# Two transformer blocks on one core: where the last modulation rows are read

### What does this kernel compute?

```python
mods = silu(c) @ ada_w[layer] + ada_b[layer]          # 6 x 1024
sh1, sc1, g1, sh2, sc2, g2 = split(mods, 6)
h = rms_norm(x, norm_g[0]) * (1 + sc1) + sh1
x = x + g1 * (mixer(h) @ w_out)
h = rms_norm(x, norm_g[1]) * (1 + sc2) + sh2
x = x + g2 * feed_forward(h)
```

### Which lines change?

Layer 2 reads three rows instead of two in its last six up-projection pairs, and six instead of eight before each of its three additions. The last sixteen rows and their biases move from the start of the third mixer to its output projection: six, five and five before the three additions, then the biases. Of these, four are requested ahead of the output projection's weights, and the rest behind them. In both first layers the requests in the down-projection stand three units earlier in the queue.

```diff
-        ADA_TURNS = [[24] + [2] * FC + [8, 8, 8, 0], [0] + [2] * FC + [8, 8, 8, 0]]
+        ADA_TURNS = [[24] + [2] * FC + [8, 8, 8, 0], [0] + [2] * 16 + [3] * 6 + [6, 6, 6, 0]]
...
-        ADA_FOX = EARLY - 16 - sum(map(sum, ADA_TURNS))
+        assert EARLY - 16 - sum(map(sum, ADA_TURNS)) == 16
...
-                    elif at >= U_UP + 10 and (at - U_UP) % 5 == 1:
+                    elif at - U_UP in (8, 13, 18):
                         load_ada(next(turns))
...
                 load_unit(io["stream_fox"][k], B_FOX + k)
-                if k >= RING - 1:
-                    load_ada(2)
+                if k in (U_FOX - DC - 1, U_FOX - 1):
+                    load_ada(4 if k < U_FOX - 1 else EARLY)
...
-            do_ada(ADA_FOX)
-            mods(3, 0, 6)
             seq(V.memset(vF, 0.0), "vF_zero")
...
             attention(("attF",), fox_units(), F0)
-            residual(5, ("foxout",), 2, 2)
+            residual(5, ("foxout",), 2, 2, (6, 5, 5, 0), lambda: mods(3, 0, 6))
             experts(0)
```

### What did one profiled run look like?

How to read it: one execution, slowest core, us unless ns; L and a number is a source line. 1 busy time by engine, 2 the same in 40 slices (tenths; PEclk the granted TensorE clock), 3 DMA queues, 4 the chain that set the end, 5 groups by cost and what they waited for, 6 DMA issues and landing times.

```text
span 2515.5 us, 45757 instructions
## 1 busy us (share of the span) xinstructions
PE 2433.3 (97%) x17188; PEld 2286.2 (91%) x17188; DVE 1623.8 (65%) x3768; ACT 848.1 (34%) x2205; POOL 287.6 (11%) x378
## 2 busy tenths in 40 slices
PE   5989999999999999999999999999999999999999
PEld 4878889888888978999999999988899999999998
DVE  6785664673665552795887883334639958878634
ACT  2542120344211112323665540022622246655300
POOL 0020110011010001010111111100300101111111
PEclk8999999999999999999999999989999999999999
DMA  9337888422887852599999999963037989999997
GB/s 368 111 121 297 305 281 325 161 68 93 319 304 285 322 187 85 186 414 361 391 405 384 406 405 414 392 213 123 18 107 278 415 329 410 408 375 413 407 414 295
DMA packets 172064, 729.14 MB, mean 290 GB/s; under 512 B 19216, under 2 KB 19728, under 8 KB 146960
## 3 DMA queue, kind: packets, MB, share of 16 engines
q1 hardware_dynamic: 143568, 523.86, 55.8%
q0 software_dynamic: 27648, 201.34, 19.7%
q10 hardware_dynamic: 704, 2.10, 0.4%
HBM read 724.07 MB, written 1.05 MB: 288 GB/s over the span
## 4 chain that ended last, share of the span: by engine, by line
PE 85%; DMA 6%; DVE 5%; ACT 2%; issue 1%; SPq 0%; DVEq 0%; ACTq 0%
PE banks L732 37%; PE lev L1103 22%; PE banks L1049 20%; DMA ring<-in_peer_u 3%; PE lev L732 2%; DMA extra<-in_ada 2%; DMA arena<-in_ada 1%; PE banks L1030 1%; PE lev L1030 1%; DVE arena L1754 1%; DVE arena L1922 1%; ACT arena L1363 0%; PE lev L873 0%; ACT arena L1337 0%; DVE arena L1838 0%
## 5 line engine op out<-in xcount | busy, mean ns | idle before, releaser
L732 PE MATMUL banks<-hT,ring 128*128 128x256 f32 (+1 forms) x3024 | 632.7, 371 | 22.4 <-ACT hT L1281 22.2
L732 PEld LDWEIGHTS banks<-hT,ring 128*128 128x128 f32 x3024 | 554.5, 192 | 97.5 <-issue 21.5
L1049 PE MATMUL banks<-hT,ring 128*128 128x160 f32 x4096 | 579.2, 301 | 3.0 <-DMA ring<-in_peer_u 2.9
L1103 PE MATMUL lev<-arena,ring 128*128 x4096 | 576.5, 301 | 0.0
L1049 PEld LDWEIGHTS banks<-hT,ring 128*128 128x128 f32 x4096 | 559.2, 190 | 4.6 <-DMA ring<-in_peer_u 2.1
L1103 PEld LDWEIGHTS lev<-arena,ring 128*128 128x128 f32 x4096 | 558.9, 190 | 0.0
L1725 POOL DMA_INDIRECT arena<-in_peer_rows,keysb x192 | 183.9, 958 | 1138.6 <-DVE consts L2132 680.7
L732 PE MATMUL banks<-arena,ring 128*128 128x256 f32 (+2 forms) x1648 | 284.7, 334 | 5.9 <-issue 4.6
L732 PEld LDWEIGHTS banks<-arena,ring 128*128 128x128 f32 x1648 | 258.7, 192 | 30.7 <-issue 4.9
L2179 DVE SCALAR_TENSOR_TENSOR extra<-consts,chT 128x192 bf16<-128x192 f32 x640 | 223.9, 410 | 17.8 <-ACT arena L1410 17.7
L2144 DVE CUSTOM_DVE_ANT_0 arena<-arena 128x1024 f32<-128x1024 f32 x64 | 78.2, 1222 | 165.7 <-DMA arena<-in_peer_rows,keysb 165.7
(11 more groups left out here) (280 smaller groups left out, 2303.8 us busy)
## 6 DMA issues: line engine op xcount, KB each, us to landing
ring<-in_peer_u SPq DMA_DIRECT2D x256, 512.0 KB
ring<-in_peer_v SPq DMA_DIRECT2D x256, 512.0 KB
ring<-in_stream_first SPq DMA_DIRECT2D x192, 512.0 KB
arena<-in_ada SPq DMA_DIRECT2D x104, 512.0 KB, 5.2
extra<-in_ada SPq DMA_DIRECT2D x88, 512.0 KB, 5.2
ring<-in_stream_nsa SPq DMA_DIRECT2D x45, 512.0 KB
ring<-in_stream_fox SPq DMA_DIRECT2D x41, 512.0 KB
arena<-in_peer_rows,keysb POOLq DMA_INDIRECT x192
```

The source lines that it names most:

```text
L732: ins = nc.tensor.matmul(o, lhsT, rhs, start=start, stop=stop, **kw)
L1049: ins = nc.tensor.matmul(banks[k // 2 % 4][:, (k % 2) * ND:(k % 2 + 1) * ND], ring[:, u % RING, c], hT[:, c, NS:T], start=c == 0, stop=c = ...
L1103: ins = nc.tensor.matmul(lev[c // 4][:, (c % 4) * T + NS:(c % 4 + 1) * T], ring[:, u % RING, c], a[:, bass.ds(g, 1), k], start=False, stop ...
```

### How fast was the old version?

| | |
|---|---|
| measured, median of 3 | 2516.19 us |
| the profiled execution | 2517.34 us |
| its span | 2515.5 us |
| TensorE busy | 2433.3 us (97%) |
| VectorE busy | 1623.8 us (65%) |
| ScalarE busy | 848.1 us (34%) |
| mean granted TensorE clock | 0.989 |
| HBM traffic | 288 GB/s over the span |

### Did it help?

About level: a run takes 0.15% less time than it did.

The changed kernel takes 2512.16 us (median of 19 runs, 2508.61 to 2515.09), the one before 2516.23 us (median of 19 beside them): 4.1 us or 0.16% less. The ratio is 0.9985, with a 95% interval of 0.9978 to 0.9991, which is 2.3 to 5.5 us. The forecast was 2511.4 us, and 0.47 for a change within 0.2%. The profiled execution of the changed kernel took 2515.09 us, the longest of its runs, and that of the kernel before 2517.34 us; the two profiles lie 2.3 us apart, less than the medians.

The account below looks back on a forecast made before the run. The prediction took TensorE, 97% busy, to bound the kernel, so only its idle or slow stretches could give time. Its terms summed as 2516.2 - 7.3 + 2.5 = 2511.4 us, range 2507.5 to 2515.5.

Parts of the forecast that it names:

- The gain in the projection: Third mixer's projection: waits 3.22 + 1.30, slow products about 2, slow clock about 1, less half a microsecond; estimated 7 us.
- The two waits: Third mixer's projection: TensorE waits 3.22 us for the forget gate's bank and 1.30 us for ScalarE; both counted as gain.
- The half microsecond kept for a remaining wait on ScalarE: Third mixer's projection: less than half a microsecond taken off the gain for ScalarE's remaining copy.
- Why the forget gate was late: Third mixer's projection: VectorE reads sixteen modulation rows first, each waiting for its transfer, the last at 893.31.
- The loss in the output projection: Output projection: sixteen rows and additions take 28 to 29 us, third addition ends 2 to 6 us later; 2.5 us lost.
- the slack: Output projection: 1 to 2 us between the third addition's end and TensorE wanting its squares.
- That the transfers and not VectorE's passes fill that stretch: Output projection: VectorE has room, but twelve rows are requested as slots come free; sixteen need 25 us.
- The six rows beside the second layer's up-projection: Up-projection: they stay hidden, as VectorE idled 2.3 us of each 6.9 us pair and a row takes 1.3.
- the strongest way to a slower kernel: Up-projection: weight queue stalls 1 to 2 us in six pairs, output projection loses 5; 2522 us; slower 0.07.
- The earlier requests in the down-projections: Down-projections: they gain at most half a microsecond.

### Why was the prediction right, with its loss mis-sized?

The forecast was 2511.4 us, in a range of 2507.5 to 2515.5; the measured time is 2512.16 us, 4.1 us less than before. **The main cause: sixteen passes of VectorE over modulation rows no longer stand ahead of its work for the forget gate, so TensorE finds the PSUM bank free that it waited for (one of the four accumulators that the projections use in turn). That is worth 7.9 us in the profiled execution; 6.1 us of it were lost again in the output projection, where the rows were put, since their transfers come late.** In a kernel that leaves the rows in the projection and reads them behind the forget gate, with twelve of their requests seven weight units later and the small changes in layers 1 and 2 kept, the time was 2508.66 us. That is 8.2 us less than the kernel before beside it (3.8 to 9.6 us by the interval of the ratio), with the gain in the projection and no loss in the output projection.

- **The gain in the projection** was forecast at 7 us from its terms; the sum carried 7.3, and no term states the 0.3. From the begin of the third mixer to its first output tile TensorE took 122.69 us before and 114.83 us after, 7.86 us less. The two waits were 4.52 us of it (3.22 for VectorE, 1.30 for ScalarE behind it). The rest, 3.3 us, was slow clock: 2.3 us in the records that waited and 1.1 us in the 160 behind them (35.77 us before, 34.70 after). The granted clock was at its lower level after a wait: 0.53 in 898.4 to 904.0 us of the kernel before, where TensorE had stood still for 3 us; it was 1.00 in this stretch afterwards. The half microsecond kept for a remaining wait on ScalarE didn't come: the eight records follow each other. The Trainium skill, "TensorE: Matmul & The Clock Gate", Part 1, has two states, 2.4 GHz when busy and 1.2 GHz after idling; the traces agree, with 1.00 before the waits and 0.50 to 0.53 after them.
- **Why the forget gate was late** was said to be the sixteen rows, each waiting for its transfer. In VectorE's timeline eight of the sixteen passes waited for one. And of the 12.0 us by which the gate was read later (897.89 instead of 885.89), 3.3 us lie behind the last row: the biases and a memset of 1.76 us. What a kernel would gain that moves these alone was not run.
- **The loss in the output projection**, forecast as 2.5 us, is the step that failed: it was mis-sized and measured 6.1 us (76.13 instead of 70.03 us from the first output tile to the first expert tile). The mechanism was as forecast: twelve rows are only requested as slots come free, so the third addition to the residual ended 5.9 us later, and TensorE waited 3.13 us for the squares of it, which makes the slack 2.8 us. The sum took the addition to be 2 to 6 us later and the slack 1 to 2 us; its own figures, a start at 976 and 28 us of work, of which the biases behind the addition are 1 us, give 1003, 5.5 us later than before, so the 2.5 us were low even by them. What it left out is the clock, though it had been counted on the side of the gain: 0.50 in the 5 us around and after the end of the wait, so that 16 records took 3.62 instead of 1.95 us. The wait is 3.1 of the 6.1 us, the slow products the other 3.0.
- **That the transfers and not VectorE's passes fill that stretch** was how the forecast argued, and it held. With the twelve transfers left out, but all sixteen passes made, VectorE was 3.8 us sooner, TensorE had no wait, and the kernel took 2508.54 us (ratio 0.9967); with the rows left out altogether 2507.12 us. These two and the kernel with the rows behind the gate lie 3.5 to 5.0 us below the changed kernel by their medians, less than the 6.1 us of its profile, which is of its longest execution. A row landed 5.1 us after its request in the median of the twelve (4.3 to 6.6), against 1.27 us for its pass. The Trainium skill, "DMA: Bandwidth & Descriptors", Anatomy of one DMA, states a fixed part of about 2 us and 436 GB/s for the rest on GpSimd's path; 3.2 us for 512 KB is an estimate from that, and the trace here, on SyncE's path with several transfers in flight, shows more.
- **The six rows beside the second layer's up-projection** were forecast to stay hidden, and did: TensorE has no wait in the up- and down-projection of that layer. What was named as the strongest way to a slower kernel, a weight queue that three rows a pair hold up, did not occur.
- **The earlier requests in the down-projections**, forecast at half a microsecond at most, brought 0.8 us in this profile: the third mixer began at 852.17 instead of 852.96. All of it is there by the end of layer 1, whose rows are otherwise unchanged: the next mixer begins at 448.87 instead of 449.66, and 0.44 us of that is a wait of TensorE in layer 1's down-projection that is gone. The begin of the third mixer lies 0.7 us apart among four kernels with the earlier requests (851.78 to 852.47), so the size is not sharp.
- **The sum.** By the two profiles 0.8 + 7.9 - 6.1 = 2.6 us at the first expert tile, by the medians 4.1 us; both are within the interval of 2.3 to 5.5 us. With the terms as measured the sum would have been 2513.6 us. That the median lies 0.8 us from the forecast is therefore in part luck: the gains were sized too low, the loss by more, and the median came out 1.5 us better than the profiled terms. Where these 1.5 us lie, no run settles. Between profiles of single executions the stretch from the first expert tile to the end varied from 1466.3 to 1470.2 us, and the wait in the output projection was 3.13 us in one and 4.54 us in another kernel with the same output projection.

### What carries over to other kernels?

Work that nothing waits for is best put behind what the bottleneck engine waits for, on the same engine and in the same stage, before it is moved to another stage: here the kernel that did so was 8.2 us faster than the one before, the one with the move 4.1 us. The intervals of the two times touch (3.8 to 9.6 and 2.3 to 5.5 us); the traces tell them apart, with the first expert tile 8.35 us ahead in the one and 2.55 us in the other. When a wait of TensorE is priced, the slow products behind it belong to the price on both sides of the sum: here they were about 3 us, 3.3 beside waits of 4.5 us, 3.0 beside 3.1, and 2.6 beside 4.5 in a kernel that moved the rows without the changes in layers 1 and 2. An idle engine is no room for streamed work unless the data are there: here four slots, with 5.1 us from request to landing, did not keep up with passes of 1.27 us. Whether more slots or earlier requests would have been enough in the output projection was not run.

### What did the runs show that was not expected?

In the profiled execution of the changed kernel a wait of 3.1 us cost nearly twice its length, and the products with halves of the tokens were at the lower clock until past 1000 us. Heavy traffic did not slow TensorE: with DMA at 0.95 and 344 GB/s in the projection its records took the same 3.60 and 34.70 us as with 0.29 and 101 GB/s. VectorE's sixteen passes, three additions and biases fitted into the output projection as soon as no transfer was waited for: TensorE took 70.01 us to the first expert tile with them and without them.
